# A hybrid decoder layer: the values of the dilated heads as the weight operand of their products

### Which function is being tuned?

```python
a = dilated_attention(dq.reshape(B, S, N_HEADS_DIL, HEAD_DIM) * (HEAD_DIM ** -0.5), dk..., dv..., rel_bias)
...
    p = jnp.exp(logits - mx)
    den = jnp.sum(p, axis=-1, keepdims=True)
    o = jnp.einsum('bghnqk,bghnkc->bghnqc', p, vb.astype(jnp.float32)) / den
...
mix = jnp.concatenate([a.reshape(B, S, D_DIL), o_gla.reshape(B, S, D_GLA_V), o_mem.reshape(B, S, D_MEM)], axis=-1)
y = (mix * jax.nn.silu(gate)) @ w_out[l]
x = x + rmsnorm(y, norm_post_w[l])
```

### What does the change do?

For the dilated heads the operands change places: the values of a head (64 high and 64 low columns) are the weight operand, and `pT_hi` and `pT_lo`, now side by side in one buffer, stream as 256 columns in one matmul for each key block. The result is by channel: partitions 0 to 63 hold the sums of the high values and 64 to 127 those of the low values, each for both parts of the attention weights. ScalarE copies the half on the other partitions to those of the head, VectorE makes two additions. The gates of a head are scaled by its inverse denominator in natural order while the head's weights are turned; TensorE turns the scaled gates of a pair ahead of the second head's products, and one multiplication on VectorE with the turned gates gives the gated pair by channel. The separate gating and the separate turning of a pair go away; its split into high and low parts stays, and is done from SBUF.

```diff
--- before.py
+++ after.py
@@ -229,9 +229,9 @@
 
 LAST_PAIR = {FIRST["o2"] + 3 * s // 2: s for s in range(KT - 1)}
 
-GATE_AT = {END["g0"] - 1: 0, END["g1"] - 1: 1, **{UNITS.index((f"dk{g}", 0)): g + 1 for g in range(1, 6)}, END["dk5"] - 1: 7, max(LAST_PAIR): 8}
-MIX_TURNS = {UNITS.index(("dv2", 5)): 0, UNITS.index(("dv2", 6)): 1, **{UNITS.index((f"dk{g}", 1)): g + 1 for g in range(1, 6)},
-             FIRST["o2"] + 1: 7, max(LAST_PAIR) + 2: 8}
+GATE_AT = {END["g0"] - 1: 0, END["g1"] - 1: 1, UNITS.index(("dk1", 0)): 2}
+MIX_TURNS = {UNITS.index(("dv2", 5)): 0, UNITS.index(("dv2", 6)): 1, UNITS.index(("dk1", 1)): 2}
+MIX_SPLITS = {**MIX_TURNS, **{UNITS.index((f"dk{g}", 0)): g + 1 for g in range(2, 6)}, FIRST["o2"]: 7, max(LAST_PAIR): 8}
 O_COPIES = {("o3", O3_FIRST + 1): "o0", ("o3", O3_FIRST + 2): "o1", ("o3", O3_FIRST + 3): "o2"}
 O_SQUARES = {("o3", O3_FIRST + 2): "o0", ("o3", O3_FIRST + 3): "o1", ("o3", O3_FIRST + 4): "o2"}
 
@@ -405,8 +405,7 @@
                 over_v = sb("over_v", [P, KB, N_DIL, 2 * DH], F32, ph1)
             vhl = sb("vhl", [P, KB, N_DIL, 2 * DH], F32R, ph)
             sc = sb("sc", [P, 2, KB * P], F32, ph)
-            pT_hi = sb("pT_hi", [P, KB, P], F32R, ph)
-            pT_lo = sb("pT_lo", [P, KB, P], F32R, ph)
+            pT = sb("pT", [P, KB, 2, P], F32R, ph)
             tab = sb("tab", [P, 2, KEYS], F32, ph)
             qT_hi = sb("qT_hi", [P, P], F32R, ph)
             qT_lo = sb("qT_lo", [P, P], F32R, ph)
@@ -424,6 +423,9 @@
         wpost = [over_h[:, c // 2, c % 2 * 8:c % 2 * 8 + 8, KEYS:TOK_A] for c in range(4)]
         at_a = mix[:, :].rearrange("p (b c) -> p b c", b=NBLK // 2)
 
+        pT_hi, pT_lo = pT[:, :, 0, :], pT[:, :, 1, :]
+        o_sum = [mix[:, X_GLA + 3 * P * n:X_GLA + 3 * P * n + P] for n in range(2)]
+        o_moved = [mix[:, X_GLA + 3 * P * n + P:X_GLA + 3 * P * (n + 1)] for n in range(2)]
         acc, xsq0, xsq = mix[:, 0:SEQ], mix[:, SEQ:D], [at_b[:, 2 * n:2 * n + 2, :].rearrange("p b c -> p (b c)") for n in range(X_TMP)]
         ms = [mrows[j % 2][:, :] for j in range(len(HALVES))]
         lrn, diag, invk = e1[0:2 * 32, :], e2, qnat[:, 0:KEYS]
@@ -469,7 +471,7 @@
         q_turned, q_hi, q_lo, logits, negmax_done, exps, p_turned, p_hi, p_lo, o_done, den_done, o_half, head_done = sems(
             "q_turned", "q_hi", "q_lo", "logits", "negmax_done", "exps", "p_turned", "p_hi", "p_lo", "o_done", "den_done", "o_half", "head_done")
         at_hi_done, at_lo_done, gate_w_in, hi_pool, gated = sems("at_hi_done", "at_lo_done", "gate_w_in", "hi_pool", "gated")
-        at_hi_early, at_lo_early, half_least = sems("at_hi_early", "at_lo_early", "half_least")
+        at_hi_early, at_lo_early, part_done = sems("at_hi_early", "at_lo_early", "part_done")
         tab_landed = sems("tab_landed0", "tab_landed1")
         tab_ready, twins_set, twin_exp, carried = sems("tab_ready", "twins_set", "twin_exp", "carried")
 
@@ -516,6 +518,10 @@
             slot = RAW_SLOT[u][0]
             n = 8 + slot - RAW
             return w_lo[:, slot, :] if slot < RAW else vhl[:, n // 2, n % 2 * 4:n % 2 * 4 + 4, :].rearrange("p h c -> p (h c)")
+
+        def turned(r):
+
+            return o_sum[(r - 3) % 2] if r > 2 else ps[:, ROUND_BANK[r], 0:ROUNDS[r][1] * P]
 
         def mixed(hi, b, n=1):
 
@@ -930,6 +936,12 @@
                             m, b0, nb = turns(kind, n, t)
                             act.wait_ge(p_turned, m + 1)
                             act.activation(pT_hi[:, b0:b0 + nb, :], ps[:, TB, 0:nb * P].rearrange("p (b c) -> p b c", c=P), ACT.Copy).then_inc(p_hi, 1)
+                    if kind == "dil" and k == AT_VALUES[kind][hd]:
+
+                        act.wait_ge(o_done, n + 1)
+                        mine, other = slice(hd * DH, (hd + 1) * DH), slice((1 - hd) * DH, (2 - hd) * DH)
+                        w = (hd + 1) * P
+                        act.activation(o_moved[g % 2][mine, 0:w], ps[other, OB, 0:w], ACT.Copy).then_inc(o_half, 1)
                     if k == AT_EXPS[kind][hd]:
                         act.wait_ge(negmax_done, n + 1)
                         w = KEYS if kind == "dil" else MEM
@@ -950,7 +962,7 @@
 
                 b0, nb = ROUNDS[r]
                 act.wait_ge(m_turned, r + 1)
-                act.activation(mixed(True, b0, nb), ps[:, ROUND_BANK[r], 0:nb * P].rearrange("p (k c) -> p k c", c=P), ACT.Copy).then_inc(m_hi, 1)
+                act.activation(mixed(True, b0, nb), turned(r).rearrange("p (k c) -> p k c", c=P), ACT.Copy).then_inc(m_hi, 1)
 
             act.dma_start(cols[:, :], norm_cols).then_inc(cols_in, 16)
             act.dma_start(xta[:, 0, 0:P], x_t[0, :, 0:P]).then_inc(cols_in, 16)
@@ -1006,8 +1018,8 @@
                     hi(u + 1 + AHEAD)
                 if u + 1 == END[name] and name in SEC_NO and name[0] != "o" and name != "g3":
                     evac(name)
-                if u in MIX_TURNS:
-                    mix_hi(MIX_TURNS[u])
+                if u in MIX_SPLITS:
+                    mix_hi(MIX_SPLITS[u])
                 if u == NU - 1 - AHEAD:
 
                     act.preload_act_table_set("sqrt_and_others")
@@ -1200,11 +1212,8 @@
 
                 if r < 2:
                     j, (c, n), at, heads = r, GATE_COLS[r][0], 0, (g_mixed, 1)
-                elif r == 2:
+                else:
                     j, (c, n), at, heads = 3, GATE_COLS[3][1], 2 * P, (head_done, N_MEM)
-                else:
-                    p = r - 3
-                    j, c, n, at, heads = 2 + p // 4, p * P, P, p % 4 * P, (head_done, N_MEM + 2 * p + 2)
                 dve.wait_ge(evac_act, SEC_NO[f"g{j}"] + 1)
                 dve.wait_ge(*heads)
                 dve.tensor_tensor(mix[:, c:c + n], mix[:, c:c + n], sg[:, j % 2, at:at + n], ALU.mult).then_inc(gated, 1)
@@ -1215,7 +1224,7 @@
                 if r == 0:
                     dve.wait_ge(invk_set, 1)
                 dve.wait_ge(m_hi, r + 1)
-                dve.tensor_tensor(mixed(False, b0, nb), ps[:, ROUND_BANK[r], 0:nb * P].rearrange("p (k c) -> p k c", c=P),
+                dve.tensor_tensor(mixed(False, b0, nb), turned(r).rearrange("p (k c) -> p k c", c=P),
                                   r32(mixed(True, b0, nb)), ALU.subtract).then_inc(m_lo, 1)
 
             def keys_in(h):
@@ -1338,9 +1347,9 @@
                     carry(logits, 2 * a + half + 1)
                     for hd in range(2):
                         dve.tensor_tensor_reduce(sc[:, hd, c], ps[:, LB + hd, 0:KEYS // 2], tab[:, hd, c], 1.0, 3e38,
-                                                 ALU.add, ALU.min, least[:, hd, half:half + 1]).then_inc(half_least, 1)
+                                                 ALU.add, ALU.min, least[:, hd, half:half + 1]).then_inc(part_done, 1)
                         if half == 1:
-                            dve.wait_ge(half_least, 4 * g + 3 + hd)
+                            dve.wait_ge(part_done, 6 * g + 3 + hd)
                             dve.tensor_tensor(amax[:, hd:hd + 1], least[:, hd, 0:1], least[:, hd, 1:2], ALU.min).then_inc(negmax_done, 1)
                 for hd in range(2):
                     n = 2 * a + hd
@@ -1355,12 +1364,34 @@
                             dve.wait_ge(p_hi, m + 1)
                             dve.tensor_tensor(pT_lo[:, b0:b0 + nb, :], ps[:, TB, 0:nb * P].rearrange("p (b c) -> p b c", c=P),
                                               r32(pT_hi[:, b0:b0 + nb, :]), ALU.subtract).then_inc(p_lo, 1)
-                    if k == AT_VALUES[kind][hd]:
-
+                    if kind == "dil" and k == AT_TURN[kind][hd][1]:
+
+                        j, c = 2 + g // 4, (2 * g + hd) * DH
                         dve.wait_ge(exps, n + 1)
                         dve.reciprocal(arden[:, hd:hd + 1], aden[:, hd:hd + 1]).then_inc(den_done, 1)
                         dve.wait_ge(den_done, n + 1)
-                        c = (2 * g + hd) * DH + (0 if kind == "dil" else X_MEM)
+                        dve.wait_ge(evac_act, SEC_NO[f"g{j}"] + 1)
+                        scaled = dve.tensor_scalar(mix[:, c:c + DH], sg[:, j % 2, g % 4 * P + hd * DH:g % 4 * P + (hd + 1) * DH], arden[:, hd:hd + 1], None, ALU.mult)
+                        if hd == 1:
+                            scaled.then_inc(gated, 1)
+                    if kind == "dil" and k == AT_VALUES[kind][hd]:
+
+                        mine, total = slice(hd * DH, (hd + 1) * DH), o_sum[g % 2]
+                        first, second = (ps[mine, OB, 0:P], ps[mine, OB, P:2 * P]) if hd == 0 else (ps[mine, OB, 0:P], o_moved[g % 2][mine, P:2 * P])
+                        dve.wait_ge(o_done, n + 1)
+                        dve.wait_ge(o_half, n + 1)
+                        dve.tensor_tensor(total[mine, :], first, o_moved[g % 2][mine, 0:P], ALU.add).then_inc(part_done, 1)
+                        dve.wait_ge(part_done, 6 * g + 5 + hd)
+                        dve.tensor_tensor(total[mine, :], total[mine, :], second, ALU.add).then_inc(head_done, 1)
```

(39 more changed lines are left out.)

### Where does the old version spend its time?

How to read it: one execution, slowest core, us unless ns; L and a number is a source line. 1 busy time by engine, 2 the same in 40 slices (tenths; PEclk the granted TensorE clock), 3 DMA queues, 4 the chain that set the end, 5 groups by cost and what they waited for, 6 DMA issues and landing times.

```text
span 657.8 us, 10548 instructions; the slowest of 8 cores (652.5 to 657.8 us)
## 1 busy us (share of the span) xinstructions
PE 632.1 (96%) x3854; PEld 559.5 (85%) x3854; DVE 285.1 (43%) x517; ACT 361.4 (55%) x691; POOL 387.4 (59%) x332
## 2 busy tenths in 40 slices
PE   7999999999989999999999999999989999999884
PEld 6888888888978888888899989999979989899563
DVE  3799635535693222222302312312234344343687
ACT  5788446755863454445544655546483434434664
POOL 1333336637757565556556666577786585685473
PEclk8999999999999999999999999999999999999898
DMA  8988444453555677767776767645666333456672
GB/s 230 278 227 255 121 124 104 148 146 95 145 156 140 181 207 189 211 181 190 211 170 170 207 179 209 182 144 172 196 183 181 114 112 113 136 143 208 204 248 75
DMA packets 65878, 113.18 MB, mean 172 GB/s; under 512 B 12087, under 2 KB 18423, under 8 KB 65828
## 3 DMA queue, kind: packets, MB, share of 16 engines
q1 hardware_dynamic: 62992, 106.62, 57.5%
q0 software_dynamic: 2000, 4.79, 2.7%
q10 hardware_dynamic: 836, 1.11, 0.5%
HBM read 111.39 MB, written 6.99 MB: 180 GB/s over the span
## 4 chain that ended last, share of the span: by engine, by line
PE 82%; DVE 7%; ACT 4%; DMA 3%; issue 2%; POOL 1%; DVEq 0%; ACTq 0%; SPq 0%
PE ps L1566 24%; PE ps L1488 5%; PE ps L1491 5%; PE ps L1494 5%; PE ps L1515 5%; PE ps L1516 4%; PE ps L1517 4%; PE ps L1463 4%; PE ps L1464 4%; PE ps L1462 4%; PE ps L1629 2%; PE ps L1696 1%; PE ps L1705 1%; DMA xta<-in_x_t 1%; PE ps L1670 1%
## 5 line engine op out<-in xcount | busy, mean ns | idle before, releaser
L647 POOL TENSOR_TENSOR w_lo<-w_raw,w_hi 128x512 fp32r<-128x512 f32 x236 | 311.0, 1337 | 193.1 <-ACT w_hi L724 191.3
L724 ACT ACTIVATE w_hi<-w_raw 128x512 fp32r<-128x512 f32 (+1 forms) x314 | 188.0, 622 | 157.1 <-PE ps L1566 38.9
L1566 PE MATMUL ps<-hTa_hi,w_hi 128*128 128x352 f32 (+1 forms) x352 | 93.5, 347 | 5.2 <-ACT hTb_hi L733 3.8
L1566 PE MATMUL ps<-hTa_lo,w_hi 128*128 128x352 f32 (+1 forms) x352 | 88.1, 332 | 0.0
L1051 DVE TENSOR_TENSOR w_lo<-w_raw,w_hi 128x512 fp32r<-128x512 f32 x62 | 54.2, 879 | 77.1 <-ACT w_hi L724 76.8
L1566 PE MATMUL ps<-hTa_hi,w_lo 128*128 128x352 f32 (+1 forms) x320 | 79.9, 331 | 0.0
L1515 PE MATMUL ps<-w_hi,hTa_hi 128*128 128x256 f32 x240 | 68.6, 286 | 0.8 <-POOL w_lo L647 0.7
L1566 PEld LDWEIGHTS ps<-hTa_hi,w_hi 128*128 128x128 f32 x352 | 58.2, 191 | 12.1 <-issue 4.5
L1516 PE MATMUL ps<-w_lo,hTa_hi 128*128 128x256 f32 x240 | 67.2, 280 | 0.0
L1517 PE MATMUL ps<-w_hi,hTa_lo 128*128 128x256 f32 x240 | 67.1, 280 | 0.0
L1566 PEld LDWEIGHTS ps<-hTa_lo,w_hi 128*128 128x128 f32 x352 | 58.4, 190 | 0.0
(11 more groups left out here) (263 smaller groups left out, 1264.5 us busy)
## 6 DMA issues: line engine op xcount, KB each, us to landing
w_raw<-in_w_units SPq DMA_DIRECT2D x274, 256.0 KB, 3.8
w_raw<-in_x_units SPq DMA_DIRECT2D x32, 256.0 KB, 3.5
xta<-in_x_t SPq DMA_DIRECT2D x15, 384.0 KB, 6.1
bias_tables<-bias_rows SPq DMA_DIRECT2D x24, 160.0 KB, 4.2
over_v<-in_w_units SPq DMA_DIRECT2D x14, 256.0 KB, 3.5
w_raw<-in_w_units SPq DMA_DIRECT2D x16, 192.0 KB, 5.6
tab<-bias_tables POOLq DMA_DIRECT2D x12, 256.0 KB, 4.0
xtb<-in_x_t SPq DMA_DIRECT2D x16, 128.0 KB, 6.8
```

Source lines behind the costliest of these rows:

```text
L647: pool.tensor_tensor(low(u), raw(u), r32(w_hi[:, u % PARTS, :]), ALU.subtract).then_inc(lo_pool, 1)
L724: act.activation(dst[:, 0:n], src[:, 0:n], ACT.Copy).then_inc(hi_done, 1)
L1566: mm = pe.matmul(out_, wt, (thi, tlo)[part], start=first and n == 0 and opens, stop=final and n == len(passes) - 1 and closes)
```

### How long did it take before?

| | |
|---|---|
| time, median of 3 runs | 659.6 us (658.66 to 659.74) |
| profiled execution | 659.58 us, span 657.8 us on the slowest core |
| PE busy | 632.1 us (96%), 3854 matmuls |
| PEld (weight loads) busy | 559.5 us (85%) |
| DVE, ACT, POOL busy | 285.1, 361.4, 387.4 us |
| chain that ended last | PE 82%, DVE 7%, ACT 4%, DMA 3%, issue 2%, POOL 1% |
| value products of the dilated heads | lines 1705 and 1706, 495.6 to 637.5 us |

### Faster or slower?

The edit hardly moved the run time (+0.39%).

The kernel took 661.25 us (median of 11 runs, lowest 660.21) against 658.5 us for the kernel before, measured beside it. The ratio is 1.0039, with a 95% interval of 1.0023 to 1.0056: it is slower by 0.4%, some 2.6 us. Three of the 11 runs fell in a slower state of the chip (717.63 to 724.19 us); the ratios, and the times of the experiments, go by the other runs alone. The profiled execution took 660.21 us, its span is 657.7 us.

The account below looks back on a forecast made before the run. The prediction took TensorE to bound the five K sections and the last dilated pair. It summed 6.0 + 0.6 + 1.3 - 0.3 = 7.6 us saved, giving 652.0 us, between 648.8 and 656.5, with 0.91 for faster.

Parts of the forecast that it names:

- Six loads and 256 columns instead of twelve short matmuls save 0.10 us a block: In the dilated heads' value products, 0.12 us replaces a pair's 0.22 us: 0.10 us for each of 72 blocks, 7.2 us.
- The K sections are bound by TensorE, so the saving comes off in full: In the five K sections TensorE has next to no idle time, so the ten heads there give their full 6.0 us.
- The last pair gives half of its 1.2 us: In the last pair of dilated heads other engines are busy too, so only half of 1.2 us comes off, 0.6 us.
- Two waits of 2.0 and 0.7 us shrink by 1.3 us: TensorE's waits behind the gating ending the last K section and behind the last gating: 1.3 us counted as saved.
- The new work on VectorE and ScalarE is mostly covered and costs 0.3 us: Per head, two partition-crossing additions on VectorE and a ScalarE copy, mostly covered; 0.3 us lost in the last pair.
- The way to the other side: ScalarE and VectorE stand still for each head's products; TensorE waits 0.8 us a head, 9.6 us: 661.6 us; slower 0.05.

### Why was the prediction wrong?

I forecast 652.0 us, 1.2% faster; the kernel became 0.4% slower, 661.25 us against 658.5 beside it. **The main cause: the change gives VectorE a new instruction from SBUF to SBUF, the scaling of the gates, and puts it just ahead of TensorE's work; it can't run while GpSimd masks the next pair's tables or splits weights, and TensorE waits.** The instruction takes 0.25 us alone, 1.6 us at the second head in each of the first four K sections (the stretches in which the keys of the next pair of heads are made), and 3.9 to 4.5 us in the fifth and last on five of eight cores. With nothing changed but the place of GpSimd's masking, behind the scaling, its median fell from 768 to 255 ns and the kernel took 655.54 us, 0.68% faster than before instead of 0.39% slower: 1.07%, 7.1 us.

- **Six loads and 256 columns instead of twelve short matmuls save 0.10 us a block.** Right: 0.71 us a head in the chain, against 12 matmuls at 0.14 and 0.08 us in turn, 1.32 us.
- **The K sections are bound by TensorE, so the saving comes off in full.** Right for the first four: with the exchange of the operands alone, a K section fell from 25.4 to 24.2 us, twice 0.61 us. Wrong for the fifth: that stage took no less (26.6 us or more against 26.3), since at its end TensorE waits for VectorE's low part of the keys, which GpSimd holds up as well (4.92 us on one core for an instruction that takes 0.52). With the exchange alone the kernel took 653.88 us, 5.4 us under the kernel before; my sum had 6.6 us for the heads.
- **The last pair gives half of its 1.2 us.** With the exchange alone the stage from its queries to the last matmul fell from 36.1 to 35.4 us (medians of cores that lie up to 2.6 us apart). With the whole change it was 36.2: a new wait of 1.4 to 1.7 us for a unit's low part stands there.
- **Two waits of 2.0 and 0.7 us shrink by 1.3 us.** They did shrink, by 2.0 us together on the slowest core, and gave nothing: ahead of the first stands the larger stall of the same section, and in place of the second the new wait of 1.4 to 1.7 us.
- **The new work on VectorE and ScalarE is mostly covered and costs 0.3 us. This is the step that failed.** The prediction counted two additions and a copy for each head; the scaling of the gates, which TensorE has to wait for, it did not name, and so put at nothing. Between the exchange alone and the whole change lie 1.21% (0.9918 to 1.0039), 8.0 us, and 7.1 us of them came back when GpSimd's masks made way for the scaling. In its place: TensorE waited 0.83 us at each of pairs 0 to 3, which eats most of the 1.22 us that the two heads save there; the transpose of 0.30 us behind the wait takes more. So a K section fell from 25.4 to only 25.3 us. In the last one the wait was 3.1 to 3.6 us on five of eight cores. On four of these TensorE's clock was down behind it: on the slowest it was granted at 0.59 over the next 4 us, and the products and matmuls there took 1.5 us longer.
- **The way to the other side was named wrongly, and its 661.6 us is close to the measured time by luck.** It had ScalarE and VectorE standing still for each head's products, so that the next weights come late. Without ScalarE's wait and its copy the kernel took 660.42 us (ratio to the kernel before 1.0009, against 1.0039), with K sections of the same 25.3 us: that is not where the time went. The waits stood ahead of the products. It also had the additions cross partitions; in the kernel ScalarE's copy does that.

The row that should have warned me was in front of me: the gating of 128 columns, two operands in SBUF, took 1.30 us in the chain at the end of the last K section. The shortest instruction of its line took 0.29 us (count, then the shortest, median and longest duration in ns):

```profile
L1210 DVE TENSOR_TENSOR mix<-mix,sg x9: 286/422/1371, 376.6 to 639.4; 128x128 f32<-128x128 f32 x6, 128x512 f32<-128x512 f32 x2, 128x256 f32<-128x256 f32 x1
```

I read the 1.30 us as a cost that goes away. It was a price that the new scaling, and the second head's addition of two operands in SBUF, would pay as well; the instructions that they replace read PSUM and took 0.28 us each time (282 to 289 ns for all 32 instructions of their two lines on every core). The Trainium skill says so in "SBUF — State Buffer", section "Who interferes with whom": VectorE in a two-port mode, or with two inputs in SBUF, and GpSimd exclude each other, and a `tensor_scalar` can enter such a mode; an instruction with at most one SBUF input outside those modes is free of it. This case's trace agrees on who is held up: while GpSimd masked, an addition with one operand in PSUM took 0.29 us, and the addition with two SBUF inputs right behind it 2.89 us. Which mode the scaling ran in, no trace shows. By the page the one that comes second waits for the other's whole instruction; here the wait went on over parts of three instructions of GpSimd that stood back to back, 4.16 us, and the measurement decides.

Where the new scaling was given to ScalarE, the kernel took 656.17 us, 0.49% under the kernel before: the K sections fell to 24.3 us, but in the last one the new addition from SBUF to SBUF met GpSimd instead (2.7 to 3.2 us), and five cores waited 2.2 to 2.7 us. With GpSimd's masks moved no core waited so long there. By the times alone the two can't be told apart (0.9951 and 0.9932, with intervals that overlap).

### What carries over to other kernels?

A short instruction on an engine that is half idle is not cheap by that. Ask which memory its operands lie in and what GpSimd does at that moment, and take the price from the longest instances of like instructions in the trace, on every core, not from the mean. When a saving makes the bound engine wait for a new operand, give the operand slack, or move the other engine's long run behind it: one wait on GpSimd was worth 7 us here. Where the metric is the slowest of eight cores, a stall that comes on some cores can count in full.

### What did the runs show of the hardware?

- GpSimd's run of back-to-back instructions was waited out by VectorE as a whole: 4.16 us over parts of three of them in the last K section, 3.92 to 4.45 us on the other four cores that stalled; on the remaining three (0.54 to 0.55 us), and at pairs 0 to 3, it got in behind the first, there after 1.62 us. Which of the two happens the runs don't settle.
- Who comes first decides, within tenths of a microsecond: begun 0.18 us ahead of the masking the scaling took 0.27 us, begun 0.11 us behind it 1.62 us.
- TensorE's idle time can be paid twice: after 3.35 us without work the next 4 us ran at a granted clock of 0.59, for 1.5 us more. It need not be: on another core of the same run the clock stayed at 1.00 behind a wait of 3.19 us.
